# A feed-forward block in one stage, and in two stages with the squared activations via DRAM

## The chip, the cores and the metric

The kernel runs on one core of a Trainium2 chip. The metric is the device time of one execution in microseconds (us). Five engines work from their own queues and wait for each other on semaphores: TensorE (PE: matmuls; PEld is its weight load), VectorE (DVE), ScalarE (ACT), GpSimd (POOL) and SyncE (SP, which here only issues DMAs). SBUF is the memory on the core, PSUM the eight banks that the matmuls write; POOL reads and writes SBUF alone here.

## The reference

The program is a decoder trunk of two layers over 1,024 tokens of width 1,024, in float32. Each layer mixes tokens (attention, a state-space group and a gated recurrence), attends to 256 memory tokens, and ends in the feed-forward block that is changed here:

```python
D_FF = 4 * D_MODEL            # 4096
h = rms_norm(x, mlp_norm_g[l])
x = x + jnp.square(jax.nn.relu(h @ w_mlp1[l])) @ w_mlp2[l]
```

So each layer multiplies by a 1024 x 4096 matrix, squares the positive part, and multiplies by a 4096 x 1024 matrix. After the second layer one more RMSNorm gives the output.

## The kernel before

All activations are kept transposed: 128 partitions by tokens, one tile for each 128 features. `x` is `[128, 8, 1024]`. A token row is two halves of 512 (`HT`), `cols_of(half)`.

**Three matmuls for one.** A float32 operand is cut into a high part (rounded to the format fp32r) and a low part (the operand less its high part). Each block product is three matmuls: high x high, high x low, low x high. So each operand of a product needs two elementwise instructions, one that makes the high part and one that makes the low part. Each matmul has 128 x 128 weights and 512 columns.

**The block.** The 4096 hidden rows are worked in 16 rounds `f` of 256 rows (`NFP` = 16). A round has a first product and a second product.

- First product of round 0: four plain tiles (L1346). Of rounds 1 to 15: a 2 x 2 block product in seven block products for eight (`pair_products`, matmuls on L1355), 7 x 12 = 84 matmuls. The sums of the activations (`hT`, 4 of them) are made once, `sum_of` on DVE (L2165), their high parts on ACT (L1739), their low parts on POOL (`low_sums`, L757) and DVE (L2210). The sums of the weights are made on POOL in each round (L792), as are high and low parts of the seven weight operands (`split_op`, L762 and L765), which go to a ring of four slots, `ring`.
- Between the products: DVE combines the seven block products from PSUM (`combine`, L2216), with the scratch tiles `mu`, of which ACT fills one (L1765). `hidden` (DVE, L2176) applies the positive part and the norm's factor `rs`. ACT squares (L1750) and makes the high part `hmh` (L1752), DVE the low part `hml` (`hidden_lo`, L2180).
- Second product of a round: 16 units (`pair_units`, `second_unit`, L1371). A unit is one of eight output tiles by one of two halves, and takes 6 matmuls (two tiles of 128 hidden rows, three matmuls each): 96 matmuls in a round. Its weights need two operand pairs of `split_op` on POOL. DVE adds each unit from its PSUM bank into `x` (`accumulate`, L2188).

The units go round banks 4 to 7, so PE may not begin a unit before DVE has added the unit four earlier:

```python
pe.wait_ge(x_add, here(x_add, f * 16 + (n - 3)))
```

The order on each engine is that of the program text. Each engine takes its instructions in order, so an instruction that waits holds up all that stand behind it on its engine. SP issues the weight loads (`load_first`, `load_second`) in order too; each waits until POOL has released the raw block `blk(i)`, four blocks of 128 x 512.

Before the block, L859 is the helper of the plain projections; in them POOL makes both parts of the weights (L600 and L603, 128 x 1024), and DVE makes the low parts of the activations (L1819, L2086). L1831 and L2091 add squares for a norm.

## Time and profile before

| | us |
|---|---|
| median of 3 runs (2901.72 to 2904.53) | 2902.55 |
| the profiled execution: span, from first to last instruction | 2901.9 |
| the profiled execution's own time around the span | not shown by the profile |
| PE busy in it | 2849.0 (98%) |
| DVE / ACT / POOL busy | 1495.5 / 863.7 / 1599.5 |
| feed-forward block, layer 0, from round 0's second product on | 642.6 |
| the same, layer 1 | 642.6 |

The span is 0.65 us under the median of the runs. Busy time of PE is modelled and matmuls overlap, so the duration of one matmul (some 390 ns) is not its cost; the distance between the starts of successive matmuls is.

### The profile page before, as it was taken

The numbers are of one execution on the slowest core, as the hardware profiler recorded it, in microseconds if no ns is written. First come the engines' busy times: TensorE is split into PE (matmuls) and PEld (weight loads), VectorE is DVE, ScalarE is ACT, GpSimd is POOL, SyncE is SP. The second block draws the span as 40 slices with busy tenths as digits, with TensorE's granted clock in tenths as the row PEclk, the third lists the DMA queues.
The fourth block names the chain that finished last, engine by engine and source line by source line (L and its number), as shares of the span: only waits on it lengthen the run. The fifth ranks groups of instructions, "written<-read, shape, count | busy, mean of one in ns | idle before, by whom it ended". The sixth has DMA issues, their size and how long they took to land.

```text
span 2901.9 us, 36825 instructions
## 1 busy us (share of the span) xinstructions
PE 2849.0 (98%) x13294; PEld 2223.0 (77%) x13294; DVE 1495.5 (52%) x1893; ACT 863.7 (30%) x1440; POOL 1599.5 (55%) x1197
## 2 busy tenths in 40 slices
PE   8999999999999999999999999999999999999998
PEld 6766668886878888888887666688878788888886
DVE  8584456014565445554685744650346555545555
ACT  3455553223321111110224655432324111101113
POOL 4334343441487777777643335334315877777776
PEclk9999999999999999999999999999999999999999
DMA  3100011220111111111111000113101111111112
GB/s 135 48 10 5 16 37 51 88 88 15 44 44 58 46 41 57 58 47 43 56 61 41 14 1 16 46 50 109 59 22 44 42 53 58 51 44 50 58 53 77
DMA packets 61424, 140.38 MB, mean 48 GB/s; under 512 B 9232, under 2 KB 11280, under 8 KB 60688
## 3 DMA queue, kind: packets, MB, share of 16 engines
q1 hardware_dynamic: 61328, 139.06, 14.1%
q8 instruction: 65, 1.06, 0.1%
q14 instruction: 31, 0.25, 0.0%
HBM read 134.58 MB, written 4.46 MB: 48 GB/s over the span
## 4 chain that ended last, share of the span: by engine, by line
PE 88%; DVE 4%; POOL 3%; ACT 2%; issue 1%; DMA 1%; SPq 0%; POOLq 0%; DVEq 0%; ACTq 0%
PE ps L1371 23%; PE ps L1355 19%; PE ps L859 18%; PE ps L1227 6%; PE ps L1081 4%; PE ps L1111 2%; PE ps L1283 2%; PE ps L1307 2%; PE ps L1097 2%; PE ps L975 2%; PE ps L1242 1%; PE ps L1258 1%; PE ps L1177 1%; PE ps L1346 1%; PE ps L882 1%
## 5 line engine op out<-in xcount | busy, mean ns | idle before, releaser
L1371 PE MATMUL ps<-hm_h,ring 128*128 128x512 f32 x2048 | 640.9, 391 | 5.0 <-DVE hm_l L2180 4.9
L762 POOL TENSOR_TENSOR ring<-raw,ones 128x512 fp32r<-128x512 f32 x334 | 349.9, 1048 | 260.4 <-PE ps L1371 204.3
L2188 DVE TENSOR_TENSOR x<-ps,x 128x512 f32<-128x512 f32 x512 | 352.1, 690 | 273.4 <-PE ps L1371 273.0
L1371 PEld LDWEIGHTS ps<-hm_h,ring 128*128 128x128 f32 x2048 | 384.5, 188 | 97.9 <-issue 16.7
L765 POOL TENSOR_TENSOR ring<-raw,ring 128x512 fp32r<-128x512 f32 x334 | 433.3, 1297 | 26.1
L859 PE MATMUL ps<-hA,wsp 128*128 128x512 f32 x1920 | 443.2, 392 | 1.5 <-POOL wsp L603 1.4
L600 POOL TENSOR_TENSOR wsp<-raw,ones 128x1024 fp32r<-128x1024 f32 x63 | 124.7, 1979 | 562.4 <-PE ps L859 454.6
L859 PEld LDWEIGHTS ps<-hA,wsp 128*128 128x128 f32 x1920 | 360.3, 188 | 82.5 <-issue 6.2
L1371 PE MATMUL ps<-hm_l,ring 128*128 128x512 f32 x1024 | 398.9, 390 | 0.0
L1355 PE MATMUL ps<-hT,ring 128*128 128x512 f32 x1440 | 331.9, 389 | 0.2
L1355 PEld LDWEIGHTS ps<-hT,ring 128*128 128x128 f32 x1440 | 270.2, 188 | 57.0 <-POOL ring L765 1.0
L1355 PE MATMUL ps<-hB,ring 128*128 128x512 f32 x1080 | 254.8, 389 | 1.9 <-POOL ring L765 1.9
L1355 PEld LDWEIGHTS ps<-hB,ring 128*128 128x128 f32 x1080 | 202.6, 188 | 44.6 <-issue 2.7
L1371 PEld LDWEIGHTS ps<-hm_l,ring 128*128 128x128 f32 x1024 | 192.3, 188 | 38.9 <-issue 0.2
L1765 ACT ACTIVATE mu<-ps 128x512 f32<-128x512 f32 x30 | 18.0, 599 | 646.5 <-PE ps L1355 646.5
L1750 ACT ACTIVATE ps<-ps 128x512 f32<-128x512 f32 x128 | 74.5, 582 | 413.8 <-DVE ps L2176 413.8
L611 POOL TENSOR_TENSOR wsp<-raw,wsp 128x1024 fp32r<-128x1024 f32 x45 | 107.8, 2395 | 138.4 <-ACT wsp L1685 135.4
L1227 PE MATMUL ps<-hA,wsp 128*128 128x512 f32 x768 | 178.1, 391 | 1.9 <-ACT wsp L1685 1.9
L603 POOL TENSOR_TENSOR wsp<-raw,wsp 128x1024 fp32r<-128x1024 f32 x63 | 166.9, 2650 | 4.9
L1227 PEld LDWEIGHTS ps<-hA,wsp 128*128 128x128 f32 x768 | 143.7, 188 | 33.4 <-issue 3.8
L1975 DVE TENSOR_REDUCE nmx<-ps 128x1 f32<-128x256 f32 (+7 forms) x128 | 96.7, 757 | 133.1 <-PE ps L1084 131.2
L792 POOL TENSOR_TENSOR raw<-raw 128x512 f32<-128x512 f32 x120 | 154.5, 1288 | 12.4 <-POOL ring L765 5.4
(310 smaller groups left out, 3929.1 us busy)
## 6 DMA issues: line engine op xcount, KB each, us to landing
raw<-in_weight_tiles SPq DMA_DIRECT2D x248, 256.0 KB, 2.6
raw<-in_weight_tiles SPq DMA_DIRECT2D x108, 512.0 KB, 3.2
outT<-x SPq DMA_DIRECT2D x16, 256.0 KB, 2.2
x<-in_xT SPq DMA_DIRECT2D x3, 1024.0 KB, 9.6
wh<-in_head_weights SPq DMA_DIRECT2D x8, 256.0 KB, 2.6
raw_early<-in_weight_tiles SPq DMA_DIRECT2D x4, 512.0 KB, 3.7
mem_s<-in_memT SPq DMA_DIRECT2D x2, 1024.0 KB, 4.8
x<-in_xT SPq DMA_DIRECT2D x2, 512.0 KB, 5.0
```

The source lines that it names most:

```text
L600: pool.tensor_tensor(wsp[:, s, 0, :], raw[:, s, :], ones[:, 0:1].to_broadcast([P, TILE]), ALU.mult).then_inc(w_ready[s], 1)
L603: pool.tensor_tensor(wsp[:, s, 1, :], raw[:, s, :], wsp[:, s, 0, :].bitcast(F32), ALU.subtract).then_inc(w_ready[s], 1)
L611: pool.tensor_tensor(wsp[:, s, 1, :], raw[:, s, :], wsp[:, s, 0, :].bitcast(F32), ALU.subtract).then_inc(w_ready[s], 1)
L762: pool.tensor_tensor(ring[:, slot, 0, :], blk(i), ones[:, 0:1].to_broadcast([P, HT]), ALU.mult).then_inc(op_ready[slot], 1)
L765: pool.tensor_tensor(ring[:, slot, 1, :], blk(i), ring[:, slot, 0, :].bitcast(F32), ALU.subtract).then_inc(op_ready[slot], 1)
L792: pool.tensor_tensor(blk(out), blk(a), blk(b), op).then_inc(op_sum, 1)
L859: last = pe.matmul(ps[:, 2 * buf + half, 0:n], w[:, k, col:col + P], rhs(part, k, half * n, n), start=(at_k == 0 and w is w_hi and part == 0),
L1081: last = pe.matmul(dst, q[0:DQ, i * P:(i + 1) * P], k[0:DQ, j * P:j * P + w], start=True, stop=not edge)
L1227: last = pe.matmul(ps[:, 2 * (g % 2) + half, :], w[:, part, k, :], hA[:, a, k, half * HT:(half + 1) * HT], start=(k == 0 and part == 0 and ...
L1355: last = pe.matmul(ps[:, bank, :], w[:, part, k, :], rhs(a, k), start=(k == 0 and part == 0 and a == 0), stop=(k == 3 and part == 1))
L1371: last = pe.matmul(ps[:, bank, :], w[:, part, k, (m % 2) * P:(m % 2 + 1) * P], h[k][:, cols_of(half)], start=(k == 0 and part == 0 and h i ...
L2188: dve.tensor_tensor(xm, ps[:, bank, :], xm, ALU.add).then_inc(x_add, 1)
```

## The change

The block is cut in two stages.

**Stage one** makes all hidden tiles. The 15 rounds of the seven-for-eight first product now follow each other with no second product between them. `hidden_sq` (ACT) squares each half tile into `hms`, in SBUF, and SP stores it to a DRAM tensor, `hidden_tiles`. The high parts of the weight operands move from POOL to ACT (`w1_high`); POOL keeps the low parts and the sums. All four activation sums are made before the first round; half of their low parts move to DVE (`sum_low`).

**Stage two** makes the second product in eight panels of 512 hidden rows. In panels 0 to 6 it is a 2 x 2 block product (output rows x hidden rows, hidden rows x token halves) with seven block products for eight. A block product is four units of 6 matmuls on 128 x 512 columns, 24 matmuls; a panel is 7 x 24 = 168, where it was 192. Panel 7 is plain: 16 units of 12 matmuls. Weights (`raw_a`) and activations (`raw_b`, back from DRAM) come in blocks of 128 x 1024 elements, 512 KB, four of each in a panel. For each of the seven block products ACT makes the high parts of both operands (`panel_high`: `b_high`, then `a_high`). POOL makes the low parts of the weights (`a_low`) and four sums (`a_add`); DVE makes the low parts of the activations (`b_low`) and four differences (`b_sub`). DVE adds six of the seven products' units (24 in a panel) into four accumulators `z1`, `z7`, `z5`, `z6` and two quarters of `x`; the product `P_M2` stays in PSUM banks 0 to 3 over all seven panels. In panel 0 ACT copies instead (`start_z`). At the end the accumulators are folded into `x` (`fold` on POOL, `fold_to_x` on DVE).

The products run in the order M1, M2, M7, M5, M6, M4, M3. The loops over rounds are written out instead of run as loops.

```diff
+S_A11, S_A12, S_S3, S_S1, S_S2, S_A22, S_S4 = range(7)
+P_M1, P_M2, P_M7, P_M5, P_M6, P_M4, P_M3 = range(7)
+NPR = 7
+FILL_SLOT = (0, 1, 2, 3, 0, 1, 2)
+LATE_SLOT = (0, 1, 2, 3, 0, 2, 3)
...
-        hmh = [at(f"hm_h{k}", G2 + 4 * k * K, [P, T], F32R) for k in range(2)]
-        hml = [at(f"hm_l{k}", G1 + 8 * k * K, [P, T], F32R) for k in range(2)]
+        hms = [at(f"hm_s{k}", G2 + 4 * k * K, [P, T]) for k in range(2)]
...
+        a_op = [at(f"a_op{s}", slots[s], [P, 2, 2, HT], F32R) for s in range(SLOTS)]
+        b_op = [at(f"b_op{s}", slots[s] + 8 * K, [P, 2, 2, HT], F32R) for s in range(SLOTS)]
+        raw_a = [at(f"raw_a{n}", o, [P, 2, HT]) for n, o in enumerate((G1, B + 8 * K, B + 32 * K, B + 40 * K))]
+        raw_b = [at(f"raw_b{n}", o, [P, 2, HT]) for n, o in enumerate((G1 + 8 * K, B + 44 * K, B + 12 * K, B + 36 * K))]
+        z1 = at("z1", A + 32 * K, [P, 4, HT])
+        z7 = at("z7", A + 40 * K, [P, 4, HT])
+        z5 = at("z5", B + 48 * K, [P, 4, HT])
+        z6 = at("z6", B + 56 * K, [P, 4, HT])
...
+        hm_d = nc.dram_tensor("hidden_tiles", [DEPTH, FF // P, P, T], F32, kind="Internal").ap()
...
+                    def store_hidden(f, n, k, half):
+                        sp.wait_ge(hm_sq, here(hm_sq, 4 * f + n + 1))
+                        sp.dma_start(hm_d[layer, 2 * f + k, :, cols_of(half)], hms[k][:, cols_of(half)])\
+                            .then_inc(hm_st, 16)
+                    def load_a(b, rows, j):
+                        t = 2 * R_MLP + 8 * b + 4 + 2 * rows
+                        sp.dma_start(raw_a[2 * rows + j][:, :, :],
+                                     wt[layer, t:t + 2, :, j * HT:(j + 1) * HT].rearrange("s p c -> p s c"))\
+                            .then_inc(blk_ready[2 * rows + j], 16)
+                    def load_b(b, k, half, stored=4 * NFP):
+                        sp.wait_ge(hm_st, here(hm_st, stored * 16))
+                        sp.dma_start(raw_b[2 * k + half][:, :, :],
+                                     hm_d[layer, 4 * b + 2 * k:4 * b + 2 * k + 2, :, cols_of(half)].rearrange("r p t -> p r t"))\
+                            .then_inc(ld_b[2 * k + half], 16)
...
-                    def split_op(i, slot, fill):
-                        pool.tensor_tensor(ring[:, slot, 0, :], blk(i), ones[:, 0:1].to_broadcast([P, HT]),
-                                           ALU.mult).then_inc(op_ready[slot], 1)
-                        pool.wait_ge(op_ready[slot], here(op_ready[slot], fill * 2 + 1))
-                        pool.tensor_tensor(ring[:, slot, 1, :], blk(i), ring[:, slot, 0, :].bitcast(F32),
-                                           ALU.subtract).then_inc(op_ready[slot], 1)
-                        pool.wait_ge(op_ready[slot], here(op_ready[slot], fill * 2 + 2))
...
+                    def w1_low(g, i, src):
+                        n = g * NPR + i
+                        pool.wait_ge(a_hi, here(a_hi, n + 1))
+                        pool.tensor_tensor(ring[:, FILL_SLOT[i], 1, :], blk(src), ring[:, FILL_SLOT[i], 0, :].bitcast(F32),
+                                           ALU.subtract).then_inc(a_lo, 1)
+                        pool.wait_ge(a_lo, here(a_lo, n + 1))
+                    def w1_add(g, n, out, a, b, op):
+                        pool.tensor_tensor(blk(out), blk(a), blk(b), op).then_inc(a_sum, 1)
+                        pool.wait_ge(a_sum, here(a_sum, 4 * g + n + 1))
+                    def w1_first(g):
+                        w1_raw(g, 0)
+                        w1_low(g, S_A11, 0)
+                        w1_raw(g, 1)
+                        w1_low(g, S_A12, 1)
+                        w1_raw(g, 2)
+                        w1_add(g, 0, 0, 0, 2, ALU.subtract)
+                        w1_raw(g, 3)
+                        w1_add(g, 1, 2, 2, 3, ALU.add)
+                        if g == 0:
+                            low_sums(0)
+                        w1_low(g, S_S3, 0)
+                        w1_low(g, S_S1, 2)
+                        w1_add(g, 2, 0, 3, 0, ALU.subtract)
...
+                    def a_low(n, slot, side, raw_t):
+                        pool.wait_ge(a_hi, here(a_hi, W1_FILLS + n + 1))
+                        op = (a_op, b_op)[side][slot]
+                        pool.tensor_tensor(op[:, 1, :, :], raw_t[:, :, :], op[:, 0, :, :].bitcast(F32), ALU.subtract).then_inc(a_lo, 1)
+                        pool.wait_ge(a_lo, here(a_lo, W1_FILLS + n + 1))
+                    def a_add(b, n, out, x0, x1, op):
+                        pool.tensor_tensor(raw_a[out][:, :, :], raw_a[x0][:, :, :], raw_a[x1][:, :, :], op).then_inc(a_sum, 1)
+                        pool.wait_ge(a_sum, here(a_sum, W1_SUMS + 4 * b + n + 1))
+                    def a_fill(b, i, src):
+                        a_low(b * NPR + i, slot_of(b, i), 0, raw_a[src])
+                    def a_fill1(b):
+                        a_raw(b, 1)
+                        a_fill(b, S_A12, 1)
+                        a_raw(b, 2)
+                        a_add(b, 0, 0, 0, 2, ALU.subtract)
+                        a_raw(b, 3)
+                        a_add(b, 1, 2, 2, 3, ALU.add)
+                    def a_fill23(b):
+                        a_fill(b, S_S3, 0)
+                        a_fill(b, S_S1, 2)
+                        a_add(b, 2, 0, 3, 0, ALU.subtract)
...
+                        a_fill(b, S_S2, 0)
+                        a_add(b, 3, 1, 1, 0, ALU.subtract)
+                        a_fill(b, S_A22, 3)
+                        a_fill(b, S_S4, 1)
+                        if b + 1 < LAST:
+                            a_raw(b + 1, 0)
+                            a_fill(b + 1, S_A11, 0)
+                            a_fill1(b + 1)
+                            a_fill23(b + 1)
...
+                    def panel_product(b, p):
+                        w = a_op[slot_of(b, p)].rearrange("p a s (r m) -> p a s r m", m=2 * P)
+                        h = b_op[slot_of(b, p)]
+                        pe.wait_ge(a_lo, here(a_lo, W1_FILLS + fills_done(b, p)))
+                        pe.wait_ge(b_lo, here(b_lo, fills_done(b, p)))
+                        if b == 0 and p == P_M2:
+                            pe.wait_ge(hm_sq, here(hm_sq, 4 * NFP))
+                        for q in range(4):
+                            v = b * 24 + 4 * (p - (p > P_M2)) + q
+                            if p == P_M2:
+                                bank = q
+                            else:
+                                bank = 4 + q
+                                if v == 0:
+                                    pe.wait_ge(p1_kept, here(p1_kept, NFP - 1))
+                                elif v == 1:
+                                    pe.wait_ge(c_add, here(c_add, NPR * (NFP - 1) - 4))
+                                elif v == 2:
+                                    pe.wait_ge(hm_sq, here(hm_sq, 4 * NFP - 2))
+                                elif 4 <= v < 20:
+                                    pe.wait_ge(z_init, here(z_init, v - 3))
...
+                                    pe.wait_ge(x_add, here(x_add, v - 19))
+                            for r in range(2):
+                                for part, a in ((0, 0), (0, 1), (1, 0)):
+                                    last = pe.matmul(ps[:, bank, :], w[:, part, q // 2, r, (q % 2) * P:(q % 2 + 1) * P], h[:, a, r, :],
+                                                     start=(r == 0 and part == 0 and a == 0 and (p != P_M2 or b == 0)),
+                                                     stop=(r == 1 and part == 1 and (p != P_M2 or b == LAST - 1)))
+                            last.then_inc(u_done, 1)
...
-                    def pair_units(f):
-                        for n in range(16):
-                            if n in (0, 4):
-                                pe.wait_ge(hm_lo, here(hm_lo, f * 4 + 2 + n // 2))
-                            pe.wait_ge(x_add, here(x_add, f * 16 + (n - 3)))
-                            if n in (0, 2, 8):
-                                pe.wait_ge(op_ready[unit2(n)[0] // 2], here(op_ready[unit2(n)[0] // 2], f * 6 + 2))
-                            elif n == 10:
-                                pe.wait_ge(op_ready[3], here(op_ready[3], f * 4 + 2))
-                            second_unit(n)
...
+                    def panel_high(b, i):
+                        b_high(b, i, (0, 2, 1, 0, 0, 2, 3)[i])
+                        a_high(b, i, (0, 1, 0, 2, 0, 3, 1)[i])
...
+                    def start_z(p, z):
+                        for q in range(4):
+                            act.wait_ge(u_done, here(u_done, units_before(0, p) + q + 1))
+                            act.activation(z[:, q, :], ps[:, 4 + q, :], ACT.Copy).then_inc(z_init, 1)
...
+                    def b_low(b, i, src):
+                        dve.wait_ge(b_hi, here(b_hi, fills_done(b, i)))
+                        op = b_op[slot_of(b, i)]
+                        dve.tensor_tensor(op[:, 1, :, :], raw_b[src][:, :, :], op[:, 0, :, :].bitcast(F32), ALU.subtract).then_inc(b_lo, 1)
+                    def b_sub(b, n, out, x0, x1):
+                        dve.tensor_tensor(raw_b[out][:, :, :], raw_b[x0][:, :, :], raw_b[x1][:, :, :], ALU.subtract).then_inc(b_sum, 1)
+                        dve.wait_ge(b_sum, here(b_sum, 4 * b + n + 1))
+                    def b_fill1(b):
+                        b_low(b, P_M2, 2)
+                        b_raw(b, 1)
+                        dve.wait_ge(b_lo, here(b_lo, fills_done(b, P_M1)))
+                        b_sub(b, 0, 0, 1, 0)
+                        b_raw(b, 3)
+                        b_sub(b, 1, 1, 3, 1)
+                    def b_fill23(b):
+                        b_low(b, P_M7, 1)
+                        b_low(b, P_M5, 0)
+                        dve.wait_ge(b_lo, here(b_lo, fills_done(b, P_M5)))
+                        b_sub(b, 2, 0, 3, 0)
+                    def b_fill4(b):
+                        b_low(b, P_M6, 0)
+                        b_sub(b, 3, 2, 2, 0)
...
+                    early, late = range(2), range(2, 4)
+                    for b in range(LAST):
+                        closing = b == LAST - 1
+                        panel_adds(b, P_M1, early)
+                        b_fill23(b)
+                        panel_adds(b, P_M1, late)
+                        b_fill4(b)
...
+                        panel_adds(b, P_M7, early)
+                        b_low(b, P_M4, 2)
+                        panel_adds(b, P_M7, late)
+                        panel_adds(b, P_M5, early)
+                        b_low(b, P_M3, 3)
+                        panel_adds(b, P_M5, late)
+                        panel_adds(b, P_M6)
+                        panel_adds(b, P_M4, early)
+                        b_low(b + 1, P_M1, 0)
+                        panel_adds(b, P_M4, late)
+                        panel_adds(b, P_M3, early)
+                        b_fill1(b + 1)
+                        panel_adds(b, P_M3, late)
```

## Rows read from the trace of the kernel before

**Rows 1.** The page, part 1: busy time and share of each engine.

```profile
PE 2849.0 (98%) x13294; PEld 2223.0 (77%) x13294; DVE 1495.5 (52%) x1893; ACT 863.7 (30%) x1440; POOL 1599.5 (55%) x1197
```

**Rows 2.** The view by windows: stretch, its length, busy time of each engine, granted clock, DMA.

```profile
806.40:1449.00 642.60, 639.13 (x2798) 523.60 (x2797) 339.58 (x495) 92.30 (x151) 482.93 (x402) 1.00 0.15 50
...
2887.00:2902.00 15.00, 3.75 (x9) 1.44 (x8) 9.99 (x15) 5.03 (x7) 3.00 (x3) 0.81 0.75 280
```

**Rows 3.** The same view, PE alone, the block in layer 1.

```profile
2244.00:2886.60 642.60, 638.80 (x2794) 1.00 0.15 49
```

**Rows 4.** Timeline of PE in one round: start, length, instructions of a group.

```profile
1124.39 11.04 PE L1355 MATMUL ps<-hT,ring 128*128 128x512 f32 x48
1135.27 1.98 PE L1355 MATMUL ps<-hB,ring 128*128 128x512 f32 x8
```

**Rows 5.** Timeline of ACT: the copy of the first block product, two rounds.

```profile
1121.87 0.60 ACT L1765 ACTIVATE mu<-ps 128x512 f32<-128x512 f32 x1 [22.27 <-PE ps L1355]
1163.14 0.60 ACT L1765 ACTIVATE mu<-ps 128x512 f32<-128x512 f32 x1 [22.27 <-PE ps L1355]
```

**Rows 6.** The page, part 5: count, busy us, mean ns, idle before.

```profile
L2188 DVE TENSOR_TENSOR x<-ps,x 128x512 f32<-128x512 f32 x512 | 352.1, 690 | 273.4 <-PE ps L1371 273.0
...
L765 POOL TENSOR_TENSOR ring<-raw,ring 128x512 fp32r<-128x512 f32 x334 | 433.3, 1297 | 26.1
```

**Rows 7.** Timeline of one round, POOL, DVE and ACT.

```profile
1118.97 4.01 POOL L792 TENSOR_TENSOR raw<-raw 128x512 f32<-128x512 f32 x3
...
1132.75 0.69 DVE L2216 TENSOR_TENSOR mu<-mu,ps 128x512 f32<-128x512 f32 x1 [2.03 <-PE ps L1355]
1133.48 0.70 DVE L2216 TENSOR_TENSOR ps<-mu,ps 128x512 f32<-128x512 f32 x1
...
1134.94 0.58 ACT L1750 ACTIVATE ps<-ps 128x512 f32<-128x512 f32 x1 [7.67 <-DVE ps L2176]
```

**Rows 8.** Timeline of POOL near the start of the kernel.

```profile
26.68 2.55 POOL L600 TENSOR_TENSOR wsp<-raw,ones 128x1024 fp32r<-128x1024 f32 x1 [6.30 <-PE ps L916]
29.31 3.25 POOL L603 TENSOR_TENSOR wsp<-raw,wsp 128x1024 fp32r<-128x1024 f32 x1
```

**Rows 9.** Timeline of DVE in the same stretch.

```profile
26.25 1.22 DVE L1831 TENSOR_TENSOR ss<-ss,rs 128x1024 f32<-128x1024 f32 x1
27.51 2.80 DVE L1831 TENSOR_TENSOR ss<-ss,sq 128x1024 f32<-128x1024 f32 x1
30.34 3.30 DVE L1831 TENSOR_TENSOR ss<-ss,rs 128x1024 f32<-128x1024 f32 x1
```

**Rows 10.** Timeline before the block, POOL and DVE.

```profile
774.42 2.40 POOL L603 TENSOR_TENSOR wsp<-raw,wsp 128x1024 fp32r<-128x1024 f32 x1
774.85 3.05 DVE L2086 SCALAR_TENSOR_TENSOR hB<-x,sm,hB 128x1024 fp32r<-128x1024 f32 x1 [1.22 <-ACT hB L1659]
```

**Rows 11.** The view by lines, one group of ACT: 128 x 1024, SBUF to SBUF.

```profile
L1685 ACT ACTIVATE wsp<-raw 128x1024 fp32r<-128x1024 f32 x44 | 46.7, 1060 | 161.1 <-PE ps L1227 98.7 <-DMA raw<-in_weight_tiles 41.3 <-PE ps L1242 14.5
```

**Rows 12.** Timeline at the start of the block in layer 0.

```profile
790.07 11.12 DVE L2165 SCALAR_TENSOR_TENSOR hTf<-x,sm,hTf 128x512 f32<-128x512 f32 x10
...
793.74 1.28 ACT L1466 ACT_TABLE_LOAD   x1
793.80 6.84 POOL L757 TENSOR_TENSOR hT<-hTf,hT 128x512 fp32r<-128x512 f32 x4 [6.09 <-ACT hT L1739]
...
797.44 1.03 ACT L1471 ACTIVATE rs<-ps 128x1024 f32<-128x1024 f32 x1
...
808.57 1.14 ACT L1760 ACTIVATE ring<-raw 128x512 fp32r<-128x512 f32 x2
...
814.43 1.27 DVE L2188 TENSOR_TENSOR x<-ps,x 128x512 f32<-128x512 f32 x2
```

**Rows 13.** The page, part 6: DMA issues, KB each, median us to landing.

```profile
raw<-in_weight_tiles SPq DMA_DIRECT2D x248, 256.0 KB, 2.6
raw<-in_weight_tiles SPq DMA_DIRECT2D x108, 512.0 KB, 3.2
outT<-x SPq DMA_DIRECT2D x16, 256.0 KB, 2.2
```

More of the change, by code:

```diff
@@ new lines, in fold @@
+                    def fold(n, out, x0):
+                        pool.tensor_tensor(out[:, :, :], out[:, :, :], x0[:, :, :], ALU.add).then_inc(fold_z, 1)
+                        pool.wait_ge(fold_z, here(fold_z, n + 1))
+                    for n, (slot, side) in enumerate(PLAIN_A):
+                        a_raw(LAST, n)
+                        a_low(LAST * NPR + n, slot, side, raw_a[n])
+                    if not last_layer:
+                        for s in range(2):
+                            pool.sem_inc(raw_free[s], 1)
@@ new lines, in plain_unit @@
+                    def plain_unit(n):
+                        m, half, bank = (last_unit2 if last_layer else unit2)(n)
+                        pe.wait_ge(x_add, here(x_add, units_waited(n)))
+                        for j in range(2):
+                            slot, side = PLAIN_A[2 * (m // 4) + j]
+                            w = (a_op, b_op)[side][slot].rearrange("p a s (r m) -> p a s r m", m=2 * P)
+                            slot, side = PLAIN_B[2 * j + half]
+                            h = (a_op, b_op)[side][slot]
+                            q = m % 4
+                            for r in range(2):
+                                for part, a in ((0, 0), (0, 1), (1, 0)):
+                                    last = pe.matmul(ps[:, bank, :], w[:, part, q // 2, r, (q % 2) * P:(q % 2 + 1) * P], h[:, a, r, :],
+                                                     start=(j == 0 and r == 0 and part == 0 and a == 0),
+                                                     stop=(j == 1 and r == 1 and part == 1))
+                        last.then_inc(u_done, 1)
@@ L1762, in _ @@
-                    high_sums(3)
-                    with act.Fori(1, NFP) as f:
-                        act.wait_ge(p_done, here(p_done, f * 7 - 6))
-                        act.activation(mu[0][:, :], ps[:, 0, :], ACT.Copy).then_inc(p1_kept, 1)
-                        act.wait_ge(u_done, here(u_done, f * 16))
-                        for n, (bank, k, half) in enumerate(((1, 0, 0), (2, 1, 0), (3, 1, 1), (1, 0, 1))):
-                            hidden_hi(f * 4 + (n + 1), bank, k, half)
+                    hidden_sq(0, 2, 2, 1, 0)
@@ L2247, in pair_combines @@
                         combined(7)
[L2248 to L2257 removed]
+                        hidden(M_BANK[P_M3], 1)
@@ L2258, in _, with accumulate @@
+                    def accumulate(n, place=unit2):
+                        m, half, bank = place(n)
+                        add_unit(x[:, m, cols_of(half)], bank, LAST_UNITS + n + 1)
+                        if n == 0:
+                            plain_b_low(2)
+                            plain_b_low(3)
+                        elif n in (4, 6, 9):
+                            dve.wait_ge(x_add, here(x_add, LAST_ADDS + n + 1))
+                            fold_to_x({4: 1, 6: 2, 9: 3}[n])
                     if not last_layer:
-                        accumulate(0, f * 16 + 1)
```

677 lines of the change are left out of this document (410 added, 267 removed).

## The prediction

> **What bounds the kernel now.** I read the page's busy shares first: PE is busy 98% of the span, POOL 55%, DVE 52% [rows 1]. The windows give the stretch to be changed: 642.6 us in each layer, at full granted clock [rows 2, 3]. The length of its matmuls comes from the timeline. 48 of them start at 1124.39 and the next group at 1135.27, so one costs 10.88 / 48 = 0.2267 us [rows 4]. The stretch holds 16 x 96 + 15 x 84 = 2796 matmuls, 633.8 us; 8.8 us are waits. The copy of the first block product comes every 41.27 us [rows 5], where 180 matmuls take 40.80: 0.47 us of wait in a round. So the block is PE-bound, and DVE and POOL have room, as an average over the stretch. What counts is whether they still have it in each new stage.
>
> **What is removed.** Stage two has 7 x 168 + 192 = 1368 matmuls in place of 1536. 168 less is 38.1 us per layer. The 8.8 us of old waits go too: the wait of each round is for `hidden_lo`, which disappears. New PE work: 2628 x 0.2267 = 595.7 us. Everything else is stalls, and I look for them stage by stage.
>
> **Stage one, start.** Round 1 used to have a whole second product (21.8 us) ahead of it, under which the activation sums were finished. Now it comes at once. Before, DVE made 10 of the 16 sums in 11.1 us, since a sum reads two SBUF tiles and POOL's low parts ran beside it (4 in 6.84 us) [rows 12]. Sixteen take until about 805 at that pace. The norm's factor on ACT comes only after eight high parts (about 804; its two tables, its logarithm and exponent take the 4.7 us from 793.74 to 798.47 [rows 12]). Then the queues interlock: ACT's third square waits for DVE, which makes `sum_low(1)` first (four pairs with POOL, 1.71 us each as in rows 12: to 815); ACT then makes four high parts (0.63 each) and only then S3's. POOL's S3 low part ends at about 821. PE has done M1 and M2 at 811.9. Stall 9 us per layer.
>
> **Stage one, steady.** A round is 84 x 0.2267 = 19.04 us. POOL has 7 low parts and 4 sums, 11 x 1.34 (a chain of sums has that pitch [rows 7]) = 14.7; DVE 11 instructions of 0.7. The tightest chain runs from the end of M6 to the next round's M7: 0.20 to DVE's start (it starts at 1132.75, the product having ended at 1132.55 by rows 4), four combines and `hidden` at 0.73, ACT's square 0.6, its high part of A12 0.57 [rows 7, 12], then on POOL low A12, two sums, low S3, 4 x 1.34: 10.5 us. It has 19.04 less M7, M5 and M6 (3 x 2.72), 10.9 us. It fits with 0.4 to spare, so it costs nothing; with the cover gone, each us would cost 30 (15 rounds, two layers). None of DVE's operations here reads two SBUF tiles, and such operations leave POOL alone: POOL's 1297 ns [rows 6] is the mean beside 512 `accumulate`s. DMA: 1 MB in and 1 MB out in 19 us is 110 GB/s, where rows 2 show 280. A weight block lands in 2.6 us, a store in about 2.2 [rows 13], and the shortest allowance that I find is 4 us. Nothing.
>
> **Stage two, steady: two engines on one port.** This is the step that decides. Near the kernel's start DVE and POOL ran side by side, both reading two SBUF tiles [rows 8, 9]. DVE takes 1.22 us when it is first. POOL, issued at 26.68, ends at 29.23, which is its own 1.89 us after DVE's end at 27.47, less 0.13. DVE's next is issued at 27.51 and ends at 30.31, 1.08 after POOL's end. POOL's low part (2.40 alone [rows 10]) is issued at 29.31 and ends at 32.56, 2.25 after DVE's. So they exclude each other, in order of issue, and take turns: one DVE and one POOL instruction take 3.33 us together. In a third place DVE, issued 0.43 after POOL, takes 3.05 [rows 10].
>
> The Trainium skill says the same and draws the border (SBUF — State Buffer, "Who interferes with whom"): a VectorE instruction with two SBUF inputs and a GpSimd instruction that reads SBUF hold one port pair exclusively, the second blocks fully, and one with a single SBUF input does not contend. By its words the hold is the whole instruction, so a pair would take 2.40 + 1.22 = 3.62 and a panel some 3 us more than I get below, total about 3035; the rows' 3.33 decides.
>
> In stage two all 11 of DVE's `b_low` and `b_sub` in a panel read two SBUF tiles of 1024, and all 11 of POOL's do. Before, the block had hardly any such pair. Loads of a panel: PE 168 x 0.2267 = 38.1; POOL 11 x 2.45 = 27; DVE 24 adds x 0.64 (two in 1.27 [rows 12]) = 15.4, and 11 x 1.25 = 13.8 alone or 11 x 3.33 = 36.6 always blocked. So DVE has 29.2 us at the lower bound and 52.0 at the upper, and the panel lies between 38.1 and 52.0. I place it by following the queues once round. Let M1 start at 0; a unit is 1.36, a product 5.44, an ACT high part 1.06 [rows 11].
>
> - ACT can make A12's high part only when M4 has left its slot, -5.4. POOL's low A12 runs -3.1 to -0.7. DVE has added M3's units 0 and 1 by -1.8 and issues `b_low` M2: done 0.4. POOL's and DVE's next two alternate: DVE's are done at 3.8 and 7.1. Only then comes M3's unit 2 (7.8). PE needs that bank for M1's unit 2 at 2.7: stall 5.1.
> - `b_fill23`: three more turns, with POOL's S3, S1 and sum: 12.8, 16.2, 19.5. M1's unit 2 is added at 20.2; PE, at M7's unit 2, needs it at 18.7: stall 1.5.
> - `b_fill4`: the first unblocked (22.1), the second 25.4. M7's unit 0 is added at 26.0; M5 needs it at 22.9: stall 3.1.
> - `b_low` M4 until 28.7 and `b_low` M3 until 34.5 cost 0.6 and 0.4.
> - M6, M4, M3 run free. The next M1 starts at 48.8.
>
> That is 10.7 us of stall per panel. Going round again gives the same 48.8, with 30.6 us for the 11 DVE operations, three fifths of the way between its bounds. Five such panels (1 to 5): 53.5 us per layer.
>
> **First panel.** The product M2 waits for the last square of stage one. On DVE `b_fill1(0)` stands before the last two `hidden`s; blocked by POOL it ends at 28 us after the last round's start instead of 24, and behind the last `hidden` ACT has three pairs of high parts: the last square comes at 33, M2 could start at 24.5: stall 8.5. Then M5 waits for ACT's `start_z(M7)`, which stands behind a pair of high parts that need DVE's fourth difference: 4.8. Sum 13.3. Reading from DRAM hides: eight loads of 512 KB, issued from 2.9 us on, and 3.2 us alone each [rows 13].
>
> **Closing panel and plain units.** As before, with M2's four adds in front of M7's: 5.1 + 1.5 + 5.7, and about 0.7 later: 13. The plain units need `plain_b_low(1)`, which stands behind a fold of 2,048 elements and two port turns: about 6. With 12 matmuls to a unit DVE then keeps up; the folds on POOL hide under 43.5 us of PE work. The final norm and the next layer's start are as before. Its weights can be split sooner, worth nothing where PE did not wait.
>
> **Sum per layer.** 595.7 + 9 + 13.3 + 53.5 + 13 + 6 = 690.5, against 642.6: +47.9. Two layers: +95.8. From the span, 2901.9 + 95.8 = 2997.7; the median of the runs is 0.65 above the span, so **2998 us**, 3.3% slower.
>
> **Rivals.**
>
> 1. *The port costs little* (the other side). If `b_low` and `b_sub` find POOL idle, or the engines share in small steps, the panel is PE-bound at 38.1. For it: both engines' sums fit (27 and 29 us in 38). Against it: the turns taken [rows 8 to 10], and that the three-fold groups of DVE are issued just when POOL has a chain of its own. Stalls left: start 9, first panel 5, handover 4: 613.7 per layer, 2901.9 - 57.8 = 2844. It decides when the panel stays below 41.1: 46.9 us are saved, 28.3 are spent around the panels, and 6.2 panels share the other 18.6, 3.0 us each.
> 2. *Partly blocked.* The queues slip into an order where half of the turns are avoided: panel 40 to 44, 2888 to 2938.
> 3. *Stage one stalls too.* Its chain has 0.4 us to spare over eleven steps, each with a hand-over that I took from its nearest row. If 0.5 us is missing, 15 us more: 3013. The stores, which hold up ACT's squares, would act in the same place.
> 4. *The change doesn't save matmuls.* Excluded by the count, 168 per layer.
>
> **How the numbers follow.** Port exclusion with 46 to 51 us panels, rival 3 included: 0.72, 2960 to 3035. Rival 2: 0.10. Rival 1: 0.18. A difference under 0.2% (5.8 us) can't be told from none here. Faster: 0.18 and half of rival 2, 0.23. Same 0.02. Slower 0.75. The range that holds 8 in 10 reaches from 2860, the upper edge of rival 1, to 3035, the upper edge of the likeliest case: 51 us panels (2.2 x 12.4 = 27 us more) and some of rival 3.
>
> **What the profile after would show.** The `b_low` and `b_sub` group of DVE with a mean near 2.8 us where it would be 1.22 alone, and POOL's 1024 low parts at up to 3.3 us. PE idle in front of panel units, released by DVE's adds, at M1's third unit above all; in panels 1 to 5 about 48.8 us from M1 to M1. Stage one with 19.04 us rounds and one gap of 9 us at M7 of round 1. Wrong would be: DVE means near 1.3 and 38 us panels (rival 1); or a granted clock below 1.00 in the panels. In rows 2 it falls to 0.81 only in the last 15 us, with PE busy 3.75 of them; the panels leave PE busy nearly 80%, so I take no loss.

## The result, and the profile after

The changed kernel takes 3005.18 us (median of 4 runs, 3003.57 to 3007.68); the kernel before took 2903.45 beside it. The ratio is 1.0349, 95% interval 1.0337 to 1.0362: 3.5% slower. 2998 had been predicted, and 2901.9 + 95.8 for the span; the span of the profiled execution is 3005.6, 103.7 more than before.

The page of the changed kernel, parts 1 and 4. The second line is the chain that ended last.

```profile
PE 2824.3 (94%) x12958; PEld 2192.6 (73%) x12958; DVE 1738.5 (58%) x1775; ACT 1129.2 (38%) x1762; POOL 1596.1 (53%) x897
...
PE 65%; DVE 20%; POOL 7%; ACT 3%; issue 2%; DMA 2%; SPq 0%; DVEq 0%; POOLq 0%; ACTq 0%
```

PE has 336 instructions less than in [rows 1], as the count of 168 per layer has it, and is yet busy for 4 points less of the span. The chain runs over DVE for a fifth and over POOL for 7%. POOL's busy time is what it was. So the matmuls were saved, and more time was lost than they took: most of it by waiting, some of it by matmuls that ran at a lower clock after a wait.

Where, the windows of layer 0 show. Columns: stretch, length, busy time of PE, PEld, DVE, ACT, POOL, granted clock, DMA share, GB/s.

```profile
806.40:1105.40 299.00, 291.21 (x1271) 239.96 (x1270) 125.80 (x175) 110.38 (x193) 224.33 (x170) 0.98 0.35 118
1105.40:1153.10 47.70, 39.82 (x164) 32.22 (x163) 32.42 (x22) 23.88 (x33) 35.36 (x13) 0.89 0.31 102
1153.10:1201.50 48.40, 40.47 (x170) 32.31 (x169) 43.87 (x36) 13.83 (x14) 32.62 (x12) 0.96 0.26 87
1201.50:1249.80 48.30, 41.65 (x169) 33.23 (x169) 43.78 (x36) 13.83 (x14) 32.53 (x12) 0.93 0.26 88
...
1395.90:1450.80 54.90, 44.21 (x169) 35.08 (x168) 48.91 (x42) 17.64 (x18) 36.13 (x13) 0.88 0.24 78
1450.80:1496.50 45.70, 43.13 (x183) 35.30 (x184) 32.21 (x24) 6.91 (x7) 35.51 (x9) 0.96 0.07 23
```

The first row is stage one, then come the first panel, panels 1 and 2, the closing panel and most of the plain units. In a middle panel of 48.3 us DVE is busy for 43.8, POOL for 32.5, ACT for 13.8. The first row reaches 1.3 us into the first panel, whose first matmul starts at 1104.07; the table below draws the line there. Against the forecast, in us of layer 0:

| stage | forecast | measured |
|---|---|---|
| stage one with its start, from 806.4 | 294.6 | 297.7 |
| first panel | 51.4 | 49.0 |
| panels 1 to 5 | 244.0 | 242.8 |
| closing panel | 51.1 | 54.9 |
| plain units, to 1498.7 | 49.5 | 47.9 |
| sum | 690.6 | 692.3 |

Before, the sum was 642.6 [rows 2]. DVE's and POOL's instructions in stage two, by lines (count, busy us, mean ns, idle before):

```profile
L922 POOL TENSOR_TENSOR a_op<-raw_a,a_op 128x1024 fp32r<-128x1024 f32 x102 | 282.7, 2772 | 224.6 <-ACT a_op L1989 217.0
...
L2510 DVE TENSOR_TENSOR b_op<-raw_b,b_op 128x1024 fp32r<-128x1024 f32 x98 | 219.2, 2247 | 26.3 <-ACT b_op L1976 26.2
...
L2514 DVE TENSOR_TENSOR raw_b<-raw_b,raw_b 128x1024 f32<-128x1024 f32 x56 | 182.7, 3263 | 1.0
L927 POOL TENSOR_TENSOR raw_a<-raw_a,raw_a 128x1024 f32<-128x1024 f32 x56 | 181.5, 3241 | 4.4
...
L2491 DVE TENSOR_TENSOR z<-ps,z 128x512 f32<-128x512 f32 x192 | 124.6, 683 | 31.6 <-PE ps L1588 30.9
```

`b_sub` (L2514) takes 3.26 us, which is a full turn with POOL, where the same shape took 1.22 when DVE came first [rows 9]. DVE's busy time thus contains what it waits for the port: a mean far above that of the same shape elsewhere is the sign. The adds of units (L2491) read one SBUF tile and keep their 0.68. The timelines of DVE, then POOL, then PE around the start of panel 2 show how it comes about.

```profile
1199.41 2.33 DVE L2510 TENSOR_TENSOR b_op<-raw_b,b_op 128x1024 fp32r<-128x1024 f32 x1
1201.66 6.70 DVE L2514 TENSOR_TENSOR raw_b<-raw_b,raw_b 128x1024 f32<-128x1024 f32 x2
1208.39 1.29 DVE L2491 TENSOR_TENSOR x<-ps,x 128x512 f32<-128x512 f32 x2
1209.60 1.28 DVE L2491 TENSOR_TENSOR z<-ps,z 128x512 f32<-128x512 f32 x2
1210.80 6.61 DVE L2510 TENSOR_TENSOR b_op<-raw_b,b_op 128x1024 fp32r<-128x1024 f32 x2
```

```profile
1198.26 2.40 POOL L922 TENSOR_TENSOR a_op<-raw_a,a_op 128x1024 fp32r<-128x1024 f32 x1 [3.04 <-ACT a_op L1989]
1200.74 6.54 POOL L927 TENSOR_TENSOR raw_a<-raw_a,raw_a 128x1024 f32<-128x1024 f32 x2
```

```profile
1209.14 16.65 PE L1588 MATMUL ps<-b_op,a_op 128*128 128x512 f32 x60 [4.93 <-DVE x L2491]
1227.39 0.94 PE L1588 MATMUL ps<-b_op,a_op 128*128 128x512 f32 x3 [1.60 <-DVE z L2491]
```

POOL starts its low part at 1198.26. DVE's `b_low` comes at 1199.41, waits for it, and ends at 1201.74. From there each has two more instructions and they take turns: DVE's two last 6.70 us, 3.35 each. Only at 1208.39 can DVE go on to the adds that PE has been waiting for. PE resumes at 1209.14 after 4.93 us idle. Its next 60 matmuls take 16.65 us where they would need 13.8: the granted clock is 0.50 from 1209.1 to 1213.0.

### The profile page after: what moved, and what is told of

The parts are those of the page before. It is cut to its first block, busy times and chain, and to the rows that moved or that the text cites. A ratio compares the mean times of both kernels' runs of the same rounds, so it can differ in the third digit from the quotient of the medians.

```text
span 3005.6 us, 33919 instructions
## 1 busy us (share of the span) xinstructions
PE 2824.3 (94%) x12958; PEld 2192.6 (73%) x12958; DVE 1738.5 (58%) x1775; ACT 1129.2 (38%) x1762; POOL 1596.1 (53%) x897
## 4 chain that ended last, share of the span: by engine, by line
PE 65%; DVE 20%; POOL 7%; ACT 3%; issue 2%; DMA 2%; SPq 0%; DVEq 0%; POOLq 0%; ACTq 0%
PE ps L1018 16%; PE ps L1514 12%; PE ps L1588 9%; PE ps L1386 6%; DVE raw_b L2514 6%; DVE b_op L2510 5%; PE ps L1240 4%; POOL ring L887 3%; PE ps L1270 2%; POOL raw L893 2%; PE ps L1442 2%; PE ps L1605 2%; PE ps L1466 2%; PE ps L1256 2%; DVE z L2491 2%
## 5 line engine op out<-in xcount | busy, mean ns | idle before, releaser
L1588 PE MATMUL ps<-b_op,a_op 128*128 128x512 f32 x2352 | 579.8, 409 | 109.0 <-DVE x L2491 59.2
L1588 PEld LDWEIGHTS ps<-b_op,a_op 128*128 128x128 f32 x2352 | 464.8, 199 | 223.7 <-DVE x L2491 64.2
L922 POOL TENSOR_TENSOR a_op<-raw_a,a_op 128x1024 fp32r<-128x1024 f32 x102 | 282.7, 2772 | 224.6 <-ACT a_op L1989 217.0
L887 POOL TENSOR_TENSOR ring<-raw,ring 128x512 fp32r<-128x512 f32 x210 | 272.9, 1299 | 150.4 <-ACT ring L1949 140.9
L1976 ACT ACTIVATE b_op<-raw_b 128x1024 fp32r<-128x1024 f32 x98 | 103.5, 1056 | 424.3 <-DVE raw_b L2514 279.3
L1949 ACT ACTIVATE ring<-raw 128x512 fp32r<-128x512 f32 x210 | 131.9, 630 | 274.7 <-POOL raw L893 205.0
L2510 DVE TENSOR_TENSOR b_op<-raw_b,b_op 128x1024 fp32r<-128x1024 f32 x98 | 219.2, 2247 | 26.3 <-ACT b_op L1976 26.2
L927 POOL TENSOR_TENSOR raw_a<-raw_a,raw_a 128x1024 f32<-128x1024 f32 x56 | 181.5, 3241 | 4.4
L2514 DVE TENSOR_TENSOR raw_b<-raw_b,raw_b 128x1024 f32<-128x1024 f32 x56 | 182.7, 3263 | 1.0
L2548 DVE TENSOR_TENSOR mu<-mu,ps 128x512 f32<-128x512 f32 x90 | 61.8, 687 | 189.1 <-PE ps L1514 187.1
```

What stands on the lines that cost most here:

```text
L887: pool.tensor_tensor(ring[:, FILL_SLOT[i], 1, :], blk(src), ring[:, FILL_SLOT[i], 0, :].bitcast(F32), ALU.subtract).then_inc(a_lo, 1)
L922: pool.tensor_tensor(op[:, 1, :, :], raw_t[:, :, :], op[:, 0, :, :].bitcast(F32), ALU.subtract).then_inc(a_lo, 1)
L927: pool.tensor_tensor(raw_a[out][:, :, :], raw_a[x0][:, :, :], raw_a[x1][:, :, :], op).then_inc(a_sum, 1)
L1588: last = pe.matmul(ps[:, bank, :], w[:, part, q // 2, r, (q % 2) * P:(q % 2 + 1) * P], h[:, a, r, :], start=(r == 0 and part == 0 and a == ...
L1949: act.activation(ring[:, FILL_SLOT[i], 0, :], blk(src), ACT.Copy).then_inc(a_hi, 1)
L2510: dve.tensor_tensor(op[:, 1, :, :], raw_b[src][:, :, :], op[:, 0, :, :].bitcast(F32), ALU.subtract).then_inc(b_lo, 1)
```

## Experiments

All times stand beside runs of the kernel before on the same chip.

**POOL busy, but not reading SBUF.** This kernel leaves out the low parts and the sums of the second product's weights. In stage two each of POOL's instructions on 1024 elements becomes three memsets of the tile that it would have written:

```diff
+                    def write_only(t, value):
+
+                        for _ in range(2):
+                            pool.memset(t, value).then_inc(pw, 1)
+                            pw_n[0] += 1
+                            pool.wait_ge(pw, pw_n[0])
+                        return pool.memset(t, value)
...
-                        pool.tensor_tensor(op[:, 1, :, :], raw_t[:, :, :], op[:, 0, :, :].bitcast(F32), ALU.subtract).then_inc(a_lo, 1)
+                        write_only(op[:, 1, :, :].bitcast(F32), 0.0).then_inc(a_lo, 1)
...
-                        pool.tensor_tensor(raw_a[out][:, :, :], raw_a[x0][:, :, :], raw_a[x1][:, :, :], op).then_inc(a_sum, 1)
+                        write_only(raw_a[out][:, :, :], 0.5).then_inc(a_sum, 1)
```

> Leaves out the low parts and the sums of the second product's weights: in stage two each of POOL's instructions on 1024 elements is replaced by three memsets of the same tile, so POOL stays busy about as long but reads no SBUF. Theory A (DVE and POOL exclude each other when both read SBUF, DVE with two inputs): DVE's b_low and b_sub fall from means of 2.25 and 3.26 us to about 1.22, the panels from 48.4 to 38.1 to 39 us, the first and the closing panel lose 5 and 12 us; total near 2870. Theory B (POOL is simply late, its own work is too long for its order): POOL's work is as long as before, so the panels stay at 46 us or more and the total above 2980. Theory C (the clock of TensorE, granted at 0.88 to 0.97 in the panels, sets their length): it falls with the gaps and not before them; C alone expects 48 us panels also here.

One run: 2862.84 us, before 2905.07. A middle panel in its windows, and DVE's two groups by lines:

```profile
1182.00:1220.00 38.00, 38.00 (x169) 31.21 (x168) 28.02 (x36) 14.20 (x14) 31.09 (x33) 1.00 0.32 106
```

```profile
L2519 DVE TENSOR_TENSOR b_op<-raw_b,b_op 128x1024 fp32r<-128x1024 f32 x98 | 120.1, 1235 | 65.3 <-ACT b_op L1985 65.3
...
L2523 DVE TENSOR_TENSOR raw_b<-raw_b,raw_b 128x1024 f32<-128x1024 f32 x56 | 68.4, 1221 | 1.0
```

POOL is busy for 31.1 us of a panel, as in the changed kernel (32.5). What it no longer does is read SBUF. DVE's instructions are back at 1.24 and 1.22 us and PE is busy for 38.0 of 38.0. The panel has lost 10.3 us and the program 142. This settles it: what stretches the panels is the exclusion, not the length of POOL's work (theory B). The granted clock is 1.00 here, so the low clock of the panels follows their gaps and doesn't make them (theory C).

**DVE's order.** The computation is whole; the 11 two-input instructions are spread between the adds:

```diff
-                        panel_adds(b, P_M1, early)
-                        b_fill23(b)
-                        panel_adds(b, P_M1, late)
-                        b_fill4(b)
+                        panel_adds(b, P_M1, range(1))
+                        b_low(b, P_M7, 1)
+                        panel_adds(b, P_M1, range(1, 3))
+                        b_low(b, P_M5, 0)
+                        panel_adds(b, P_M1, range(3, 4))
+                        dve.wait_ge(b_lo, here(b_lo, fills_done(b, P_M5)))
+                        b_sub(b, 2, 0, 3, 0)
+                        b_low(b, P_M6, 0)
+                        panel_adds(b, P_M7, early)
+                        b_sub(b, 3, 2, 2, 0)
+                        panel_adds(b, P_M7, late)
...
-                        panel_adds(b, P_M4, early)
+                        panel_adds(b, P_M4, range(1))
                         b_low(b + 1, P_M1, 0)
+                        panel_adds(b, P_M4, range(1, 2))
+                        b_raw(b + 1, 1)
+                        dve.wait_ge(b_lo, here(b_lo, fills_done(b + 1, P_M1)))
+                        b_sub(b + 1, 0, 0, 1, 0)
                         panel_adds(b, P_M4, late)
+                        b_raw(b + 1, 3)
+                        b_sub(b + 1, 1, 1, 3, 1)
                         panel_adds(b, P_M3, early)
-                        b_fill1(b + 1)
+                        b_low(b + 1, P_M2, 2)
                         panel_adds(b, P_M3, late)
```

> The whole computation, only DVE's order in stage two changed: its 11 two-input operations of a panel no longer stand three in a row but between the adds, so that adds run while POOL holds the port. Theory A, with the order of the queue as what turns exclusion into stalls: panels of 38.5 to 40.5 us, total 2890 to 2910. Theory A2 (DVE's and POOL's work on the port is simply too much, whatever the order): DVE needs 46 us in any order, panels of 46 to 48, total above 2980.

2915.01 us (6 runs), ratio 1.0031, interval 1.0019 to 1.0044: 90 us of the loss are gone by order alone. Its panels, from the starts of PE after the same wait in successive panels:

```profile
1195.07 19.73 PE L1588 MATMUL ps<-b_op,a_op 128*128 128x512 f32 x84 [1.12 <-DVE x L2491]
...
1236.93 19.75 PE L1588 MATMUL ps<-b_op,a_op 128*128 128x512 f32 x84 [1.12 <-DVE x L2491]
```

41.9 us from panel to panel, a little over the 38.5 to 40.5 expected, as the total is over its 2890 to 2910. The means of DVE's groups are still 1.88 and 2.87: turns are still taken, but adds now run under POOL's. A2 is refuted as put (46 us in any order).

**Order and POOL writing only.** The two edits together, with the same low parts and sums left out.

> e2_dve_order with POOL as in e1_pool_writes (leaves out the low parts and sums of the second product's weights). Theory A: with no exclusion the order matters little, so the total is within 10 us of e1_pool_writes, near 2870. If the order mattered for another reason (which adds stand ahead of which), e5 would be clearly under e1.

One run: 2859.48, 3.4 us from the first experiment. Without exclusion the order is worth next to nothing; with it, 90 us.

**The ends of the stages.** In addition to the order:

```diff
+                            hidden_sq(f, 3, M_BANK[P_M3], 0, 1)
                             panel_high(0, 2)
-                            hidden_sq(f, 3, M_BANK[P_M3], 0, 1)
                             panel_high(0, 3)
...
                         hidden(M_BANK[P_M5], 1)
                         if f == NFP - 1:
-                            b_fill1(0)
+                            b_raw(0, 1)
+                            dve.wait_ge(b_lo, here(b_lo, fills_done(0, P_M1)))
+                            b_sub(0, 0, 0, 1, 0)
+                            b_raw(0, 3)
+                            b_sub(0, 1, 1, 3, 1)
...
                         hidden(M_BANK[P_M3], 1)
+                    b_low(0, P_M2, 2)
...
                             panel_adds(b, P_M4, late)
+                            plain_b_low(1)
+                            panel_adds(b, P_M3, early)
                             fold_to_x(0)
-                            panel_adds(b, P_M3, early)
-                            plain_b_low(1)
```

> As e2_dve_order, and in addition: in the last round of stage one DVE makes the two first differences while POOL is idle and the last low part after the last hidden, ACT makes its last two squares ahead of the high parts of the third product, and in the closing panel the plain low part comes ahead of the fold. Theory A expects the 6.8 us wait of the first panel's M2 to fall to about 3 and the 2.6 us one of the plain units to vanish: 10 to 14 us under e2_dve_order in both layers together, total near 2885, under the kernel before. A rival (what is saved at M2 is lost at M7 and M5 of the same panel, since ACT's high parts come later) expects less than 3 us.

2908.52 us (10 runs), ratio 1.0011 (1.0002 to 1.0021), 6.5 us under the order alone where 10 to 14 were expected. The first panel tells why:

```profile
1106.98 5.72 PE L1588 MATMUL ps<-b_op,a_op 128*128 128x512 f32 x24 [0.19 <-DVE b_op L2510]
1115.82 7.16 PE L1588 MATMUL ps<-b_op,a_op 128*128 128x512 f32 x24 [3.13 <-POOL a_op L922]
1126.22 14.11 PE L1588 MATMUL ps<-b_op,a_op 128*128 128x512 f32 x55 [3.23 <-ACT z L2042]
```

The wait of 7.9 us for the last square has become one of 0.2; 3.1 at the next product (POOL's low part, behind ACT's later high part) and 3.2 for ACT's copies came up behind it. The rival was nearly right: most was given back in the same panel.

**The place of the next panel's differences**, and the start of stage one. First the place alone:

```diff
-                        panel_adds(b, P_M4, range(1))
                         b_low(b + 1, P_M1, 0)
-                        panel_adds(b, P_M4, range(1, 2))
+                        panel_adds(b, P_M4, early)
                         b_raw(b + 1, 1)
                         dve.wait_ge(b_lo, here(b_lo, fills_done(b + 1, P_M1)))
                         b_sub(b + 1, 0, 0, 1, 0)
-                        panel_adds(b, P_M4, late)
                         b_raw(b + 1, 3)
                         b_sub(b + 1, 1, 1, 3, 1)
+                        panel_adds(b, P_M4, late)
```

> e3_order_and_ends with only the first of the three changes, the place of the two differences. Theory A: panels of 38.5 to 40 us, total 24 to 40 us under e3_order_and_ends, near 2880. Theory A2: panels stay at 41 to 42, total near 2905.

One run: 2901.73, 7 us under the kernel without it, where 24 to 40 were expected. The start alone, on the changed kernel (`w1_low(0, S_S3)` ahead of `low_sums(0)` on POOL, `w1_high(0, S_S3)` ahead of `high_sums(1)` on ACT, `w1_high(0, S_S1)` behind it):

> The changed kernel with only the start of stage one reordered (S3's high and low part ahead of the other activation sums). The wait of 6.9 us in front of M7 of the first seven-product round falls to 0 to 2 us in both layers, total 8 to 14 us under the changed kernel, near 2994; if another engine is as late as ACT and POOL are there, the wait moves to M5 or M6 and the total stays within 3 us.

One run: 3008.5, no gain. PE at the start there:

```profile
819.25 4.36 PE L1514 MATMUL ps<-hT,ring 128*128 128x512 f32 x12 [4.95 <-POOL ring L887]
825.73 7.23 PE L1514 MATMUL ps<-hT,ring 128*128 128x512 f32 x24 [2.13 <-POOL ring L887]
```

The single wait of 6.90 us in front of M7 has become 4.95 in front of M7 and 2.13 in front of M5, again for POOL's operands. So the wait isn't a matter of that one place in the queues; that no order would shorten it is not shown. All of it together, with ACT's copies of M7 one place earlier:

> The whole computation. e3_order_and_ends with three more changes of order: DVE makes the next panel's first two differences in the stretch in which POOL waits for ACT's high part of A12 (in e3_order_and_ends each of them took 2.8 and 3.3 us, and the panel 41.9 us); at the start of stage one ACT and POOL make S3's high and low part before the second half of the activation sums; in the first panel ACT copies M7's units before its next pair of high parts. Theory A (exclusion by order of issue, so that the order decides): panels of 38.5 to 40 us, the 6.9 us wait at the start falls to 0 to 2, total 2865 to 2880, faster than both kernels. Theory A2 (the port's total load of 36.6 us and DVE's adds set a floor near 42): only the start gains, total 2893 or more.

2897.93 us (11 runs), ratio 0.9977 (0.9968 to 0.9986), a hair faster than before, not the 2865 to 2880 expected. Each of these expectations had left out the DMA. DVE's timeline at `b_sub`, and the waits on DMA:

```profile
1180.31 2.23 DVE L2514 TENSOR_TENSOR raw_b<-raw_b,raw_b 128x1024 f32<-128x1024 f32 x1
1183.52 3.35 DVE L2514 TENSOR_TENSOR raw_b<-raw_b,raw_b 128x1024 f32<-128x1024 f32 x1 [0.98 <-DMA raw_b<-hidden_tiles]
```

The second difference, now ready to run early, waits 0.98 us for its block, and so falls behind POOL, waits for it too, and takes 3.35. A PE wait of 3.70 us follows in every second panel.

**SP's order.** One swap:

```diff
+                        sp.wait_ge(b_lo, here(b_lo, fills_done(b, P_M3)))
+                        load_b(b + 1, 1, 1)
                         sp.wait_ge(a_lo, here(a_lo, W1_FILLS + fills_done(b, S_S4)))
                         load_a(b + 1, 0, 1)
                         load_a(b + 1, 1, 1)
-                        sp.wait_ge(b_lo, here(b_lo, fills_done(b, P_M3)))
-                        load_b(b + 1, 1, 1)
```

> The whole computation. e6_all_orders with one swap in SP's order: the load of the last activation block of the next panel is issued ahead of two weight loads that wait for POOL. In e6_all_orders the second difference waited for that block in every second panel (issued at 1178.3, used at 1183.5), so panels alternated near 42 and 40 us. Theory A (turns on the port decide, and the order lets adds run under them; the DMA wait is what was left): panels of 39 to 40.5 us each, total 2870 to 2885. Theory A2 (the port's load sets a floor near 41 us): total within 5 us of e6_all_orders, 2893 to 2900.

2877.08 us (4 runs), before 2904.47: ratio 0.9909, interval 0.9892 to 0.9925. The wait for that block is gone, and the mean of `b_sub` is down from 2.31 to 2.16 us. The change, with its queues in another order, is 0.9% faster than the kernel before. Two stretches of about a panel in layer 0:

```profile
1145.00:1184.00 39.00, 38.73 (x169) 31.38 (x168) 34.97 (x36) 14.31 (x14) 32.89 (x12) 1.00 0.33 108
1184.00:1224.00 40.00, 38.50 (x165) 30.61 (x166) 37.55 (x36) 13.71 (x14) 31.91 (x11) 1.00 0.32 105
```

A2's second form, a floor near 41 us from the port's load, falls. If each of the eleven pairs cost a full 3.33 us, the port would be in use for 36.6 us of 39 to 40 (an estimate); whether that sets the rest of the distance to PE's 38.1 was not tried.

## Why the prediction was right

The mechanism was right: DVE and POOL take turns, and adds that PE waits for stand behind those turns. That the sum came within 8 us of the span is in part luck. It left out matmuls at the lower clock, about 22 us, and forecast several waits too long.

- **Matmuls saved**: 336 fewer, as counted, at the old distance wherever the clock was full. Right.
- **Start, 9 us per layer**: one wait of 6.90 us in front of M7. Mechanism right, 2 us too long. DVE's `sum_low(1)` took 6.40 us for four, where 6.84 was priced. The matmuls behind the wait then made up for it:

```profile
820.47 13.70 PE L1514 MATMUL ps<-hT,ring 128*128 128x512 f32 x48 [6.90 <-POOL ring L887]
...
1090.47 11.04 PE L1514 MATMUL ps<-hT,ring 128*128 128x512 f32 x48
```

  48 of them took 2.66 us longer than 48 in a later round; the granted clock was 0.50 until 824. Later rounds added waits for POOL's operands: one of 0.49 us in layer 0, three of 1.05, 0.27 and 0.53 in layer 1.
- **Steady rounds at 19.04 us**: measured between copies of the first product (timeline of ACT):

```profile
879.82 0.58 ACT L2016 ACTIVATE mu<-ps 128x512 f32<-128x512 f32 x1
898.86 0.58 ACT L2016 ACTIVATE mu<-ps 128x512 f32<-128x512 f32 x1
917.90 0.58 ACT L2016 ACTIVATE mu<-ps 128x512 f32<-128x512 f32 x1
```

  19.04 and 19.04. The slack held in nearly all rounds (the terms of its sum add up to 10.4 us, not 10.5); rival 3 did not come.
- **Panels**: 48.8 forecast, 48.4 measured in four of the five and 49.5 in panel 3. The wait at M1's third unit was 5.1 by the schedule and 4.93 in the trace. Up to M5's first unit, 1.5 + 3.1 = 4.6 was forecast; from 1209.14 to 1227.39 it is 18.25 us, where 60 matmuls take 13.60, so 4.65. Only 1.60 of that is PE idle here, and the rest is matmuls at the lower clock. In the other middle panels the same distance is 18.24 or 18.25, whether the 60 matmuls took 15.40 us and the wait behind them 2.85, or 16.36 and 1.89: DVE sets the distance, not PE. That turns on the port cause these losses is shown by the first experiment, and that their order decides by the second. The schedule's 30.6 us for DVE's 11 operations lie three quarters of the way from 13.8 to 36.6, not three fifths; the sum doesn't use that share.
- **First panel**: 13.3 us of waits forecast, 10.9 lost. The last square was waited for 7.88 (8.5 forecast), but ACT's copies hardly (4.8 forecast). The other 2.8 are matmuls behind that wait at a granted clock of 0.50.
- **Closing panel**: 13 forecast, 16.8 lost. Up to M5 it is as forecast: 4.93 us of wait at M1's third unit (5.1), and 7.04 up to M5 (7.2), of which 4.04 are idle. Behind that, 0.7 was forecast and 4.7 came: 1.74 idle in front of the plain units, and 2.8 for matmuls at the lower clock that no later wait took up.
- **Plain units and tail, 6 us and nothing**: in layer 0, 4.4 us were lost, by the wait of 2.55 and the slow matmuls behind it. In layer 1 that wait is 0.26 us, but PE waited 6.12 us for `fpart` before the final norm's matmul (0.20 before), and the next 12 matmuls took 5.35 us where 12 need 2.72. DVE's last addition to `fpart` stands behind a fold of 2.65 us and waits for POOL's sum, which stands behind POOL's folds. I had checked PE's cover for the folds, not who else waits for them.
- **Clock, no loss**: wrong. In the middle panels of layer 0 the mean was 0.89 to 0.97, where 1.00 was expected. There it cost almost nothing, since DVE sets their length. Where PE leads, it cost: at the start 2.7 and 2.4 us (layers 0 and 1), in the first panel 2.8 and 2.9, in panels 1 to 5 1.2 and 1.2, in the closing panel 2.8 and 1.4, in the plain units of layer 0 1.6, in the tail 2.6. That is about 22 us in all, an estimate from the lengths of the same groups at full clock. Without it, if all that follows had moved up by as much, the span would have been near 2984, under the forecast.
- **Where the missing 7.9 us are** (95.8 forecast for the span, 103.7 came): from the end of round 0's first product to the first matmul behind the block, layer 0 grew from 642.6 to 691.5 us. From the same point to the final norm's second sum, layer 1 grew from 644.5 to 698.7. Over the forecast are stage one (2.2 and 4.5 us), the closing panel (3.8 and 2.4) and the end of layer 1 (2.8). Under it are the first panel (2.5 and 2.4), the middle panels (1.0 and 1.1) and layer 0's plain units (1.6). 0.7 us were lost ahead of layer 0's block (the table above counts them to stage one).
- **Rival 1** put 2844 on a port without a price; with POOL kept from reading, 2862.84 was measured. Its panels came as it said, at 38.0 us, but its stalls around them were 19 us too small.
- The mean of `b_low` and `b_sub` is 2.61 over all 154, where 2.8 was forecast.

## What to carry to other kernels

Two engines that share a port can each have less work than PE (27 and 29 us in 38, counted alone) and still set the pace. Before work with two SBUF inputs is put on DVE beside POOL, count turns, not busy time, and look at what stands behind such an instruction in DVE's queue: here adds that PE was waiting for. Place them singly, with one-input work between, so that the wait for POOL is filled. Follow a freed wait to the next one: two of the reorderings here uncovered another (ACT's, then the DMA's). And price the matmuls behind a wait of several us as slow, where nothing else holds PE up afterwards.

## What the runs showed of the hardware

- A DVE and a POOL instruction of 128 x 1024, each with two SBUF inputs, take 3.3 to 3.35 us as a pair (6.70 for two of DVE's), as in [rows 8, 9]. POOL memsets of 0.95 us each leave DVE at 1.22 to 1.24, though POOL is busy for 31 us in 38. The border that the Trainium skill draws (SBUF — State Buffer, "Who interferes with whom": a GpSimd instruction that only writes does not contend) is what this run shows. By its hold of a whole instruction the pair would take 3.62 us, an estimate (2.40 + 1.22); the runs say 0.3 less.
- TensorE's granted clock fell after waits of a few us. In the changed kernel, layer 0, it was 0.50 after 6.90 and 7.88 us idle, 0.50 to 0.59 after each 4.93 of the middle panels, and 0.61 after 1.89 (at 1275.74); after 2.74 (at 1325.28) and 1.60 (at 1227.39) it stayed at 1.00. So the length of the one wait doesn't sort these cases. After 2.55 us idle in the plain units, six matmuls took 2.93 us, where six took 1.52 later (changed kernel, timeline of PE):

```profile
1464.50 2.93 PE L1605 MATMUL ps<-a_op,a_op 128*128 128x512 f32 x6 [2.55 <-DVE b_op L2540]
...
1472.89 1.52 PE L1605 MATMUL ps<-b_op,b_op 128*128 128x512 f32 x6
```

  The first runs at the lower of the two levels (1.2 GHz; 0.50 granted from 1464.5 to 1467.5) and the second at the upper (2.4 GHz; 1.00).
- Reading 512 KB of activations back from DRAM took 5.4 us (median) to land, and 3.9 for weight blocks of the same size in stage two, where the kernel before had 3.2 [rows 13] (changed kernel, page, part 6):

```profile
raw_a<-in_weight_tiles SPq DMA_DIRECT2D x64, 512.0 KB, 3.9
raw_b<-hidden_tiles SPq DMA_DIRECT2D x64, 512.0 KB, 5.4
```
